# Query tiles of an attention head in descending order, in a one-core inference step with linear and differential attention

**Profile.** One profiled execution on the slowest core, in us unless ns is written; L12 is line 12 of the kernel. 1 busy time (PEld: TensorE's weight loads), 2 busy tenths in 40 slices (PEclk: granted clock), 3 DMA queues, 4 the chain that ended last, 5 costly groups with the idle time before them and its releaser, 6 DMA issues. The chain is left out here.

```text
span 1839.9 us, 33260 instructions
## 1 busy us (share of the span) xinstructions
PE 1633.5 (89%) x10339; PEld 1350.6 (73%) x10339; DVE 806.3 (44%) x1589; ACT 753.4 (41%) x1537; POOL 234.0 (13%) x375
## 2 busy tenths in 40 slices
PE   4598999998998969949899998989989899898698
PEld 3378988988988949938486775857668586685598
DVE  5517637537537544352524335252343424425421
ACT  2424224225125122134555455554555536455411
POOL 0010001001001000002213021120311203030000
PEclk7599988989988969969999999999999999998799
DMA  8622223124123143412222131221312213132143
GB/s 292 199 81 81 58 84 117 47 72 139 47 72 116 47 129 118 163 51 79 59 69 79 45 89 50 71 78 40 98 34 80 69 46 96 34 89 57 37 127 94
DMA packets 129200, 157.96 MB, mean 86 GB/s; under 512 B 13442, under 2 KB 104097, under 8 KB 129130
## 3 DMA queue, kind: packets, MB, share of 16 engines
q0 software_dynamic: 23776, 73.46, 13.8%
q1 hardware_dynamic: 94410, 70.54, 12.5%
q10 hardware_dynamic: 10944, 12.98, 2.1%
HBM read 127.33 MB, written 29.59 MB: 85 GB/s over the span
## 5 line engine op out<-in xcount | busy, mean ns | idle before, releaser
L1427 PE MATMUL at_psP<-at_x_high,at_w_split 128*128 128x512 f32 x1024 | 257.0, 404 | 7.6 <-DVE at_w_split L1790 7.6
L1427 PEld LDWEIGHTS at_psP<-at_x_high,at_w_split 128*128 128x128 f32 x1024 | 191.7, 190 | 51.8 <-DVE at_w_split L1790 7.7
L1398 POOL DMA_DIRECT2D at_vc<-in_cache_v x256 | 139.1, 543 | 279.6 <-issue 279.6
L1132 PE MATMUL op_ps<-op_G_high,op_w_high 128*128 128x352 f32 x384 | 127.1, 331 | 28.0 <-DVE op_G_low L1202 23.0
L1790 DVE SCALAR_TENSOR_TENSOR at_w_split<-w,mod,at_w_split 128x128 fp32r<-128x128 f32 x256 | 70.0, 346 | 185.7 <-ACT at_w_split L1620 185.7
L602 PE MATMUL gl_psP<-Hh,gl_w_high 128*128 128x352 f32 x384 | 132.4, 345 | 1.7 <-ACT gl_low L788 1.4
L602 PE MATMUL gl_psP<-Hl,gl_w_high 128*128 128x352 f32 x384 | 128.5, 335 | 0.0
L602 PE MATMUL gl_psP<-Hh,gl_w_low 128*128 128x352 f32 x384 | 128.4, 334 | 0.0
L1427 PE MATMUL at_psP<-at_x_low,at_w_split 128*128 128x512 f32 x512 | 128.1, 392 | 0.0
L1132 PE MATMUL op_ps<-op_G_low,op_w_high 128*128 128x352 f32 x384 | 125.0, 326 | 0.0
L1132 PE MATMUL op_ps<-op_G_high,op_w_low 128*128 128x352 f32 x384 | 125.0, 326 | 0.0
(11 more groups left out here) (272 smaller groups left out, 3264.6 us busy)
## 6 DMA issues: line engine op xcount, KB each, us to landing
at_kc<-in_cache_k SPq DMA_DIRECT2D x256, 64.0 KB, 2.0
at_vc<-in_cache_v POOLq DMA_DIRECT2D x256, 64.0 KB, 2.2
w<-in_w_in_a POOLq DMA_DIRECT2D x24, 512.0 KB, 7.3
gl_wm<-in_ada_w_b POOLq DMA_DIRECT2D x24, 512.0 KB, 4.6
gl_wm<-in_ada_w_kv POOLq DMA_DIRECT2D x16, 512.0 KB, 6.7
w<-in_w_in_b POOLq DMA_DIRECT2D x16, 512.0 KB, 4.9
su_w<-in_ada_w_a POOLq DMA_DIRECT2D x6, 1024.0 KB, 10.1
su_w<-in_ada_w_a SPq DMA_DIRECT2D x6, 1024.0 KB, 15.0
```

The lines of the kernel that those rows point to most:

```text
L1132: mm = nc.tensor.matmul(ps[:, u % 2, 0:THIRD], ws[:, b, k, :], thirds(gs[:, k, :])[j], start=(k == 0 and n == 0), stop=(k == KC - 1 and n ...
L1398: pool.dma_start(vc[:, bass.ds(n, 1), :], A["cache_v"][bass.ds(page, 1), :, bass.ds(i, 1), :].rearrange("n p h d -> p (n h) d")).then_inc( ...
L1427: mm = nc.tensor.matmul(psP[:, unit % 2, :], (wh, wl, wh)[n][name][:, k, :], halves((Xh, Xh, Xl)[n][:, k, :])[j], start=(r == 0), stop=(r ...
```

**Old kernel.**

| what | before |
|---|---|
| median of three runs | 1840.03 us |
| profiled execution, its own time | 1841.56 us |
| its span | 1839.9 us |
| PE (TensorE matmul) busy | 1633.5 us, 89% |
| PEld (weight load) busy | 1350.6 us, 73% |
| DVE (VectorE) busy | 806.3 us, 44% |
| ACT (ScalarE) busy | 753.4 us, 41% |
| POOL (GpSimd) busy | 234.0 us, 13% |
| mean granted TensorE clock | 0.912 |

**Computes.**

```python
def diff_scores(q, k, q_pos, k_pos):
    s = jnp.einsum('bqhcd,bkhcd->bhcqk', q, k, preferred_element_type=jnp.float32) * (DQK_B ** -0.5)
    ...
    s = s - (slopes[:, None, None] * dist)[None, :, None]
    return jnp.where(k_pos[None, :] <= q_pos[:, None], s, -jnp.inf)

def diff_weights(s, lam):
    p = jax.nn.softmax(s, axis=-1)
    return p[:, :, 0] - lam * p[:, :, 1]

def diff_attn_prompt(q, k, v, lam):
    ...
    def block(args):
        qi, i = args
        q_pos = i * Q_BLOCK + jnp.arange(Q_BLOCK)
        w = diff_weights(diff_scores(qi, k, q_pos, k_pos), lam)
        return jnp.einsum('bhqk,bkhe->bqhe', w, v32)
```

**Patch.** Position p in the loop now holds query tile `ORDER[p] = NT - 1 - p`, so that p = 0 is the tile with eight key blocks and p = 7 the one with one. Buffers, banks and semaphore counts go by position; the number of blocks, the query columns and the output columns go by tile. The group counts `WG` and their sums `WB` are listed by position. The loop itself, and the places of the calls in it, are as they were.

```diff
-        WG = [(i + 4) // 4 for i in range(NT)]
+        ORDER = [NT - 1 - p for p in range(NT)]
+        WG = [(t + 4) // 4 for t in ORDER]
...
-                    def scores(t):
+                    def scores(p):
+                        t = ORDER[p]
                         for comp in range(2):
                             rows = slice(DQ * comp, DQ * (comp + 1))
-                            if t:
-                                pe.wait_ge(s_min, 2 * NT * i + 2 * (t - 1) + comp + 1)
+                            if p:
+                                pe.wait_ge(s_min, 2 * NT * i + 2 * (p - 1) + comp + 1)
...
-                    def exps(t):
-                        n = P * (t + 1)
+                    def exps(p):
+                        n = P * (ORDER[p] + 1)
...
-                    def mins(t):
-                        n = P * (t + 1)
+                    def mins(p):
+                        n = P * (ORDER[p] + 1)
```

More of the change, by code:

```diff
@@ L1466, in scores, with weigh, values @@
                             mm.then_inc(s_sc, 1)
-                    def weigh(t, groups):
-                        pe.wait_ge(s_wc, NT * i + t + 1)
+                    def weigh(p, groups):
+                        t = ORDER[p]
+                        pe.wait_ge(s_wc, NT * i + p + 1)
                         for r in groups:
                             lo, hi = 4 * r, min(4 * r + 4, t + 1)
-                            if t or r:
-                                pe.wait_ge(s_wT, WB[NT] * i + WB[t] + r)
+                            if p or r:
+                                pe.wait_ge(s_wT, WB[NT] * i + WB[p] + r)
                             for k in range(lo, hi):
-                                mm = nc.tensor.transpose(psW[:, (k - lo) * P:(k - lo + 1) * P], S[:, slot(t), 0, k * P:(k + 1) * P], ident[:])
+                                mm = nc.tensor.transpose(psW[:, (k - lo) * P:(k - lo + 1) * P], S[:, slot(p), 0, k * P:(k + 1) * P], ident[:])
                             mm.then_inc(s_wps, 1)
[L1478 to L1481, removed]
+                    def values(p):
+                        t = ORDER[p]
+                        pe.wait_ge(s_wT, WB[NT] * i + WB[p + 1])
+                        if p:
+                            pe.wait_ge(s_oev, NT * i + p)
                         for k in range(t + 1):
-                            mm = nc.tensor.matmul(psO[:, (t % 2) * P:(t % 2 + 1) * P], v[:, k, :], wT[:, t % 2, k * P:(k + 1) * P], start=(k == 0), stop=(k == t))
+                            mm = nc.tensor.matmul(psO[:, (p % 2) * P:(p % 2 + 1) * P], v[:, k, :], wT[:, p % 2, k * P:(k + 1) * P], start=(k == 0), stop=(k == t))
                         mm.then_inc(s_pv, 1)
@@ L1689, in head, with copies, out @@
                     value_copy(2)
-                    def exps(t):
-                        n = P * (t + 1)
+                    def exps(p):
+                        n = P * (ORDER[p] + 1)
                         for comp in range(2):
[L1694 to L1699, removed]
-                            lo, hi = 4 * r, min(4 * r + 4, t + 1)
[L1701 to L1707, removed]
+                            act.wait_ge(s_min, 2 * NT * i + 2 * p + comp + 1)
+                            s = S[:, slot(p), comp, 0:n]
+                            A_(s, s, ACT.Exp, scale=-1.0, bias=nmx[:, p % 2, comp:comp + 1], accum_out=rsum[:, p % 2, comp:comp + 1]).then_inc(s_exp, 1)
+                    def copies(p):
+                        t = ORDER[p]
+                        for r in range(WG[p]):
+                            lo, hi = 4 * r, min(4 * r + 4, t + 1)
+                            act.wait_ge(s_wps, WB[NT] * i + WB[p] + r + 1)
+                            if p >= 2:
+                                act.wait_ge(s_pv, NT * i + p - 1)
+                            A_(wT[:, p % 2, lo * P:hi * P], psW[:, 0:(hi - lo) * P], ACT.Copy).then_inc(s_wT, 1)
+                    def out(p):
+                        t = ORDER[p]
+                        act.wait_ge(s_pv, NT * i + p + 1)
                         apart(act, passed["act"])
-                        A_(G[:, bass.ds(i, 1), t * P:(t + 1) * P].rearrange("p a t -> p (a t)"), psO[:, (t % 2) * P:(t % 2 + 1) * P], ACT.Copy).then_inc(s_oev, 1)
+                        A_(G[:, bass.ds(i, 1), t * P:(t + 1) * P].rearrange("p a t -> p (a t)"), psO[:, (p % 2) * P:(p % 2 + 1) * P], ACT.Copy).then_inc(s_oev, 1)
                     exps(0)
@@ L1849, in head @@
                     dve.wait_ge(s_bias, 2 * (i + 1))
-                    def mins(t):
-                        n = P * (t + 1)
+                    def mins(p):
+                        n = P * (ORDER[p] + 1)
                         for comp in range(2):
-                            dve.wait_ge(s_sc, 2 * NT * i + 2 * t + comp + 1)
-                            if t == 1:
+                            dve.wait_ge(s_sc, 2 * NT * i + 2 * p + comp + 1)
+                            if p == 1:
                                 dve.wait_ge(s_proj, i * UNITS + 2 * UNITS)
-                            if t >= 2:
-                                dve.wait_ge(s_wps, WB[NT] * i + WB[t - 1])
-                                dve.wait_ge(s_wc, NT * i + t - 1)
+                            if p >= 2:
+                                dve.wait_ge(s_wps, WB[NT] * i + WB[p - 1])
+                                dve.wait_ge(s_wc, NT * i + p - 1)
@@ L1860, in mins @@
                             apart(dve, passed["dve"])
[L1861 to L1873, removed]
@@ new lines, in mins, with combine @@
+                            V.tensor_tensor_reduce(S[:, slot(p), comp, 0:n], psS[:, 2 * comp:2 * comp + 2, :].rearrange("p a k -> p (a k)")[:, 0:n],
+                                                   bias[:, TP - n:TP], -1.0, 3.0e38, ALU.add, ALU.min, nmx[:, p % 2, comp:comp + 1]).then_inc(s_min, 1)
+                    def combine(p):
+                        n = P * (ORDER[p] + 1)
+                        dve.wait_ge(s_exp, 2 * NT * i + 2 * p + 2)
+                        V.reciprocal(rr[:, p % 2, :], rsum[:, p % 2, :]).then_inc(s_scale, 1)
+                        dve.wait_ge(s_scale, 3 * NT * i + 3 * p + 1)
+                        V.tensor_tensor(rr[:, p % 2, 1:2], rr[:, p % 2, 1:2], K["nlam"][:], ALU.mult).then_inc(s_scale, 1)
+                        dve.wait_ge(s_scale, 3 * NT * i + 3 * p + 2)
+                        V.tensor_scalar(S[:, slot(p), 1, 0:n], S[:, slot(p), 1, 0:n], rr[:, p % 2, 1:2], None, ALU.mult).then_inc(s_scale, 1)
+                        dve.wait_ge(s_scale, 3 * NT * i + 3 * p + 3)
+                        V.scalar_tensor_tensor(S[:, slot(p), 0, 0:n], S[:, slot(p), 0, 0:n], rr[:, p % 2, 0:1], S[:, slot(p), 1, 0:n],
```

**Forecast.** TensorE was taken to bound the attention heads. Per head +1.5, +1.7, -1.1 and -1.7 us made about +0.4, the clock added +0.4; eight heads at +0.8 gave +6 us, 1846 us, between 1828 and 1867.

**Outcome.** Change in run time: +0.57%.

| what | before | after |
|---|---|---|
| median | 1839.78 us (6 runs, 1837.32 to 1842.72) | 1851.05 us (6 runs, 1848.48 to 1855.0) |
| ratio to before | 1 | 1.0057, 95% interval 1.0042 to 1.0071 |
| profiled execution, its own time | 1841.56 us | 1849.1 us |
| its span | 1839.9 us | 1847.5 us |
| PE busy | 1633.5 us | 1625.9 us |

The kernel became slower by 0.57% by the ratio of its runs, 11.3 us between the medians; the two profiled executions lie 7.5 us apart, so a stage-by-stage account of them carries about two thirds of the difference. TensorE is busy 7.6 us less and the span is 7.6 us longer: about 15 us more of its time is waiting.

What follows compares the result with a forecast made beforehand.

Steps and rivals of the forecast that it cites:

- the sum: Per head, scores +1.5, chain +1.7, end behind the last softmax -1.1, last value product -1.7 us: together about +0.4 us.
- The clock: Loop opening: larger transposes and scores lie in the low-clock stretch; small tiles may lower it before the query projection: +0.4 us.
- the +0.8 us forecast: Whole head: about +0.4 us from the stages and +0.4 us from the clock; eight heads give +6 us.
- The large scores in the busy stretch: Before the loop: the large scores come into TensorE's busy stretch, about +1.5 us per head.
- TensorE idle by over 2 us at the opening: Loop opening: first tile's exponentials stay behind the value copies; TensorE should idle over 2 us where it idled 0.50.
- The chain inside the loop: Eight-block transposes and copies, 2.4 us, move into the chain; one-block ones, 0.7 us, drop out: about +1.7 us per head.
- turning the order leaves the sum of the chains as it is: Query-tile loop: the tiles' chains over ScalarE, VectorE and TensorE keep their sum when reversed; only the ends change.
- The end behind the last softmax: Head's end: eight-block transposes and copies leave; some 1.3 us of cache scores remain: -1.1 us per head.
- The last value product: Head's end: it falls from 1.95 us to about 0.25 us, -1.7 us per head.
- eight equal heads: All attention heads: eight heads counted at +0.8 us each, +6 us in all.
- the forecast's own way to a faster kernel: Clock stays high through the loop; query projection starts about 0.6 us earlier per head: 1835 us; faster given 0.26.

**Why the prediction was right in direction and a little short in size.**

Slower by 6 us was forecast, at 1846 us within 1828 to 1867 us; it became 11.3 us at 1851.05 us. The main cause is the opening: the change puts the eight-block scores beside the value projection, but leaves the tile's exponentials behind the value copies in ScalarE's list, so that the longest chain opens each head unhidden. The first transposes come 4.52 instead of 1.63 us after the second tile's scores begin. With those exponentials alone moved ahead of the second value copies, the descending order took 1828.49 us, 22.6 us less (0.9954 of the time before instead of 1.0057), while the same move in the ascending order gave 2.5 us, not clear of noise. It removes the wait and, with it, part of the low clock behind it. With idle transposes, matmuls of a constant that feed nothing, put into TensorE's gaps and the wait itself left in place, the descending order took 1843.03 us, 8.0 us less.

The direction and the place of the loss were forecast from the lists of the engines; the size came near in part by luck. With the idle transposes in both orders and the clock at 1.00, the fifth head lost 1.58 us, four times the +0.4 us that the sum held before its clock term. The clock, put at another +0.4 us, went the other way and brought the loss of that head to +0.55 us, near the +0.8 us forecast.

Term by term:

- The large scores in the busy stretch, put at +1.5 us per head, for which no row was shown: +1.51 us measured. Right.
- TensorE idle by over 2 us at the opening: 2.66 us in the fourth head, 1.79 us in the third, where the scores that fill the time took longer at a low clock. About right; the sum had no term for this wait by itself, since it took the chains' sum as unchanged.
- The chain inside the loop, put at +1.7 us for the larger transposes and copies in it: with the idle transposes in both orders, +2.89 at the opening and -0.85 after it, +2.0 us. About right in size; but its ground, that turning the order leaves the sum of the chains as it is, does not hold for orders in general. With the one-block tile put first, and the others descending behind it, the kernel took 1864.02 us, and with it put last behind an ascending order 1864.89 us, both slower than either full order. In heads with the clock at 1.00, opening and loop took 37.9 us ascending, 39.9 us descending and 41.6 us with the one-block tile first.
- The end behind the last softmax, put at -1.1 us because only 1.3 us of cache scores would remain there: -0.54 us. About 1.9 us of cache scores and one transpose remain.
- The last value product, put at -1.7 us in each of eight heads: -1.56 us in seven, nothing in the last. There no query projection follows; TensorE waits for the samples' softmax, and the shorter product only lengthens that wait. The last head lost 2.82 us. This was the term left out: the sum took eight equal heads.
- The clock, put at +0.4 us per head since more work lies in the low stretch at the opening and small tiles at the end might let it fall again: the wrong sign. Ascending, a wait of 2.65 us before the seventh value product is followed by a second low stretch in six of the eight heads (0.54 to 0.65 over the three microseconds behind it); descending, that wait is gone, and no second low stretch follows. With idle transposes in both orders, descending was 17.4 us slower, not 11.3 us, so the clock gave back about 6 us, an estimate from these medians. A clock that stays high to the end of the loop was the forecast's own way to a faster kernel; it came, and the opening outweighed it.

The last head's wait, in TensorE's timeline of before and then of after:

```profile
1704.66 2.02 PE L1483 MATMUL at_psO<-at_wT,at_v 128*128 128x128 f32 x16 [0.95 <-ACT G L1709]
...
1706.99 1.04 PE L1556 MATMUL at_psW<-at_combr,at_kc 128*128 128x16 f32 x8 [0.30 <-DVE at_combr L1900]
```

```profile
1711.03 0.49 PE L1487 MATMUL at_psO<-at_wT,at_v 128*128 128x128 f32 x2
...
1714.80 1.04 PE L1560 MATMUL at_psW<-at_combr,at_kc 128*128 128x16 f32 x8 [3.27 <-DVE at_combr L1906]
```

The product shrinks from 2.02 to 0.49 us and the wait for VectorE grows from 0.30 to 3.27 us.

The Trainium skill says in "PSUM — Partial Sum Buffer", section "Engine vs sequencer instructions", that the queues of ScalarE and VectorE are strictly first in, first out. The trace agrees: the exponentials, their minimum done at 1209.83 us, start at 1216.95 us, although ScalarE was still idle for 3.20 us, until 1213.03 us, before the copies that stand ahead of them.

**What to carry to other kernels.**

To put a tile's work beside another stage, move it in every engine's list: a chain begins where its latest member stands, and here one call on ScalarE decided between 11 us slower and 11 us faster than before. Unequal tiles in a pipelined loop do not add up to the same in every order, so look at the pairs of neighbours, and at the first and last tile, whose ends other stages cover. Price a shortened piece separately in the head or iteration that nothing follows.

**What the runs showed of the hardware.**

The clock had more in it than the order. Waits that look harmless were followed by half the clock, and 29 idle transposes per head (11 in the gaps at the opening, 2 and 16 in two waits), with no other change, took the kernel before, in ascending order, from 1840.1 to 1825.66 us, the mean granted clock of the profiled execution from 0.912 to 0.935. Busy time by engine without them (length, PE, PEld, DVE, ACT, POOL, PEclk, DMA), at the opening and at the end of the fourth head, and at the end of the third:

```profile
1211.00:1218.00 7.00, 6.09 (x20) 3.51 (x21) 3.98 (x16) 3.21 (x13) 2.15 (x4) 0.53 0.61 172
...
1248.00:1251.00 3.00, 3.00 (x16) 3.00 (x16) 2.12 (x3) 0.34 (x1) 0.00 (x0) 0.54 0.00 0
...
1137.40:1140.40 3.00, 3.00 (x27) 2.83 (x27) 2.09 (x3) 0.59 (x2) 0.00 (x0) 1.00 0.00 0
```

TensorE's wait ahead of the second and of the third of these stretches:

```profile
1248.00 3.11 PE L1483 MATMUL at_psO<-at_wT,at_v 128*128 128x128 f32 x14 [2.66 <-ACT G L1709]
...
1137.37 1.80 PE L1483 MATMUL at_psO<-at_wT,at_v 128*128 128x128 f32 x14 [2.65 <-ACT G L1709]
```

And with the idle transposes, at the opening and the end of the fourth head:

```profile
1209.00:1218.00 9.00, 7.42 (x36) 3.83 (x37) 6.15 (x22) 5.29 (x17) 2.84 (x6) 1.00 0.36 104
1238.00:1246.00 8.00, 7.02 (x54) 5.57 (x55) 4.88 (x9) 4.00 (x8) 0.00 (x0) 1.00 0.00 0
```

The clock near 0.5 came behind gaps of 0.3 to 0.8 us between the value transposes at the opening, and behind one wait of 2.66 us at the end; with those filled it stands at 1.00 in both stretches. Not every such wait is followed by it: in the first and the third head the same wait of 2.65 us was followed by 1.00. The Trainium skill, "TensorE: Matmul & The Clock Gate", section "What's actually happening", gives two states, 1.2 and 2.4 GHz, and has activity release the throttle. The trace agrees: the clock stood at 0.50 of full speed behind the change's opening wait, and at 1.00 where the gaps were filled.
